# Gelu and gate of a pair made together on ScalarE, and 136 in place of 256 candidate sums per head, in a hybrid decoder layer

## The chip, the cores and the metric

The kernel runs on one core of one Trainium2 chip. The metric is the device time of one execution, in microseconds. The median of three runs of the kernel before is 3860.48 us (3854.18 to 3860.61).

## What is computed

One layer over 1024 prompt tokens and 8 x 4 sample tokens: a sparse attention and a retention side by side, then the retrieval of experts (PEER), which most of the time goes into. Cut to that:

```python
v1, i1 = lax.top_k(s1, 16)          # per token and head (8 heads), from 128 scores
v2, i2 = lax.top_k(s2, 16)
cand = v1[..., :, None] + v2[..., None, :]        # 16 x 16 sums
cid  = i1[..., :, None] * 128 + i2[..., None, :]
sv, si = lax.top_k(cand, 16)                      # the 16 best sums
eid  = take_along_axis(cid, si)
gate = softmax(sv)
hval = einsum('thkd,td->thk', u_emb[eid], xb)     # rows of 1024 floats, gathered
coef = gate * gelu(hval)
y    = einsum('thk,thkd->td', coef, v_emb[eid])   # the other half of the gathered rows
```

All is float32. Per token 8 x 16 = 128 experts are fetched, each a row of 2048 floats (its u and its v side by side).

## The kernel before

**Tiles and stages.** The input projection of all nine tiles comes first (eight tiles of 128 prompt tokens, and the sample tile, number 8, with 32). Then every tile has a front (retention, indexer scores, the choice of 256 keys by 32 rounds of `topk`, attention), a back (output projection `out`, `add`, `norm`, queries, keys, and the choice of experts: `top`, `cand`, `best`, `gexp`, `pick`) and a ring. The front of one tile, the back of an earlier one and the ring of a still earlier one run at the same time.

**The ring.** The 128 experts of a tile are 128 slots, taken in pairs (`PAIR` = 2), 64 units a tile and 16 for the sample tile. The buffer `ring` has 8 slots (`RING`), each 128 partitions by 2048 floats. GpSimd (the `unit` of the POOL program, L1838 in its helper) gathers one slot with an indirect DMA, 128 rows of 8 KB; it waits for `row_used`, which TensorE sends when the slot of eight rows before is used up. VectorE's `unit` (L1484) waits for the slot's landing and makes the dot product of each token with its u row, into `hv`, and after the second of a pair tells `hval_ready`. ScalarE's `unit` makes the gelu of the two (L1755). VectorE then multiplies with the gates (`weigh_pair`, L1475), but not at once: the product of pair k-1 stands in the unit of pair k, between its first and its second dot. ScalarE's `spread_pair` writes the two weights as diagonals (`diag`, 4 buffers, L1747), again for pair k-1 in the unit of pair k, ahead of the gelu of pair k. TensorE's `sums` (L1030) multiplies the diagonals with the v rows into `yacc` and frees the slots. The last pair of a tile has no next unit, so a step `drain` makes its product and its diagonals.

**The choice of experts.** `cand` (L1215 by its helper `tt`) writes the 256 sums of each head, `best` takes the 16 highest of them for two heads a step (`top16`: MAX8 L1412, FIND_INDEX8 L1416, MATCH_REPLACE8 L1414, then MAX8 and FIND_INDEX8 again), and `pick` turns each place among the 256 into the two key numbers and the row number `eid`, by the place's upper and lower 4 bits.

**The order.** Each engine runs a fixed list. `make_schedule()` writes it before the run: it simulates two clocks, "P" for TensorE and "D" for VectorE, with a cost for every step, an `arrival` for the rows of a pair (2.62 us a row in the plan, a slot being free 3.4 us after its sums), and, of the steps that could begin within 0.4 us of the first one possible, it takes the one with the smallest due number. The due numbers are not changed by what has happened: unit k of tile t has 400 t + 6.25 k; the steps of a front and of a back are spread over 400 and 360 in proportion to their costs. The other engines follow the same list. ScalarE's list in particular is in order: what stands behind `unit` there (the evictions of PSUM for TensorE) waits with it.

## Time and profile before

| | |
|---|---|
| median of three runs | 3860.48 us |
| the profiled execution | 3870.04 us, its span 3868.2 us |
| TensorE (matmul) busy | 3178.7 us, 82% of the span |
| TensorE (weight load) busy | 1543.8 us, 40% |
| VectorE (DVE) busy | 2674.1 us, 69% |
| ScalarE (ACT) busy | 993.7 us, 26% |
| GpSimd (POOL) busy | 1237.8 us, 32% |
| mean granted TensorE clock | 0.93 of full speed |
| moved by DMA | 1245.72 MB, mean 322 GB/s; 1128.34 MB of it by the gathers' queue |
| chain that ended last | TensorE 44%, DMA 26%, VectorE 24%, "issue" 3% |

The profile is of one execution. A group of instructions is shown with its line, engine and operation, what it writes and reads, how often it ran, its busy time and the mean of one, and then how long its engine had been idle just ahead of it and which engine ended that idle time. A wait is given as who waited for whom. Windows cut the span into stretches.

### The profile page before, as it was taken

The numbers are of one execution on the slowest core, as the hardware profiler recorded it, in microseconds if no ns is written. First come the engines' busy times: TensorE is split into PE (matmuls) and PEld (weight loads), VectorE is DVE, ScalarE is ACT, GpSimd is POOL, SyncE is SP. The second block draws the span as 40 slices with busy tenths as digits, with TensorE's granted clock in tenths as the row PEclk, the third lists the DMA queues.
The fourth block names the chain that finished last, engine by engine and source line by source line (L and its number), as shares of the span: only waits on it lengthen the run. The fifth ranks groups of instructions, "written<-read, shape, count | busy, mean of one in ns | idle before, by whom it ended". The sixth has DMA issues, their size and how long they took to land.

```text
span 3868.2 us, 31404 instructions
## 1 busy us (share of the span) xinstructions
PE 3178.7 (82%) x9551; PEld 1543.8 (40%) x9551; DVE 2674.1 (69%) x6543; ACT 993.7 (26%) x2512; POOL 1237.8 (32%) x1084
## 2 busy tenths in 40 slices
PE   5999864988798879887987898689887389879776
PEld 2444253443354325433543453245433144334321
DVE  1222138888868778978888888988856998434655
ACT  1111122152134214421432153115222022311211
POOL 0000001444444434443443344234342124333443
PEclk9999977999999999998999899899999699889999
DMA  4111133999999999999999999889998179988998
GB/s 170 57 66 50 54 116 134 391 417 397 392 404 407 415 370 369 394 399 361 397 400 368 364 385 408 341 341 384 356 394 340 70 297 420 392 338 343 414 421 341
DMA packets 190425, 1245.72 MB, mean 322 GB/s; under 512 B 22704, under 2 KB 27184, under 8 KB 50672
## 3 DMA queue, kind: packets, MB, share of 16 engines
q0 software_dynamic: 155520, 1128.34, 72.4%
q1 hardware_dynamic: 34736, 115.37, 7.9%
q8 instruction: 77, 1.26, 0.1%
q14 instruction: 92, 0.75, 0.1%
HBM read 1220.50 MB, written 22.46 MB: 321 GB/s over the span
## 4 chain that ended last, share of the span: by engine, by line
PE 44%; DMA 26%; DVE 24%; issue 3%; ACT 1%; SPq 1%; POOL 1%; DVEq 0%; ACTq 0%; POOLq 0%
PE yacc L1030 23%; DMA weights<-in_uv,eid 19%; PE bank L857 11%; DVE weights L1484 7%; DVE kv L1346 3%; DVE tiny L1345 3%; PE bank L993 3%; DMA weights<-in_w_out 2%; PE bank L967 2%; DVE weights L1416 1%; DVE weights L1215 1%; DVE weights L1412 1%; DMA kv<-in_cache_ik,gi 1%; POOL weights L1838 1%; ACT diag L1747 1%
## 5 line engine op out<-in xcount | busy, mean ns | idle before, releaser
L1030 PE MATMUL yacc<-weights,diag 128*128 128x512 f32 (+1 forms) x4224 | 2002.5, 624 | 364.7 <-ACT diag L1747 363.4
L1838 POOL DMA_INDIRECT weights<-in_uv,eid x1056 | 1210.5, 1146 | 2578.1 <-PE yacc L1030 1875.8
L1484 DVE CUSTOM_DVE_ANT_0 weights<-weights,xn 128x1024 f32<-128x1024 f32 x1056 | 1290.2, 1224 | 597.5 <-DMA weights<-in_uv,eid 585.8
L1030 PEld LDWEIGHTS yacc<-weights,diag 128*128 128x128 f32 (+1 forms) x4224 | 802.5, 196 | 1453.6 <-issue 909.3
L1747 ACT ACTIVATE diag<-main,coef 128x128 f32<-128x128 f32 x1024 | 356.7, 394 | 1450.8 <-DVE coef L1475 1381.1
L1345 DVE MAX8 tiny<-kv 128x8 f32<-128x384 f32 (+6 forms) x224 | 245.0, 1094 | 3.0
L1755 ACT ACTIVATE gl<-hv 128x2 f32<-128x2 f32 x528 | 107.1, 203 | 530.6 <-DVE hv L1484 529.9
L1346 DVE MATCH_REPLACE8 kv<-tiny,kv 128x384 f32<-128x384 f32 (+6 forms) x224 | 241.6, 1079 | 0.0
L967 PE MATMUL bank<-weights 128*128 128x512 f32 (+1 forms) x288 | 158.4, 687 | 87.0 <-DMA weights<-in_w_out 85.8
L857 PE MATMUL bank<-weights 128*128 128x512 f32 (+3 forms) x560 | 229.6, 572 | 0.0
L857 PE MATMUL bank<-weights,mid 128*128 128x512 f32 (+1 forms) x448 | 183.2, 570 | 0.0
L857 PEld LDWEIGHTS bank<-weights 128*128 128x128 f32 (+1 forms) x560 | 97.4, 175 | 130.2 <-issue 125.4
L993 PEld LDWEIGHTS bank<-weights 128*128 128x128 f32 x1152 | 133.9, 192 | 16.0 <-issue 15.6
L1250 DVE TENSOR_TENSOR weights<-Hb,weights 128x80 f32<-128x80 f32 (+5 forms) x15 | 5.8, 387 | 190.6 <-ACT tinya L1637 190.3
L993 PE MATMUL bank<-weights 128*128 128x128 f32 (+1 forms) x1152 | 134.1, 275 | 0.8 <-ACT weights L1708 0.8
L967 PEld LDWEIGHTS bank<-weights 128*128 128x128 f32 (+1 forms) x288 | 56.7, 206 | 175.9 <-issue 173.9
L1416 DVE FIND_INDEX8 weights<-weights 128x8 uint32<-128x128 f32 (+1 forms) x396 | 125.4, 328 | 0.0
L857 PEld LDWEIGHTS bank<-weights,mid 128*128 128x128 f32 x448 | 84.8, 190 | 96.7 <-issue 91.8
L1412 DVE MAX8 weights<-weights 128x8 f32<-128x128 f32 (+1 forms) x396 | 112.6, 325 | 3.0 <-ACT weights L1732 1.6
L1250 DVE TENSOR_TENSOR weights<-spare,weights 128x80 f32<-128x80 f32 (+2 forms) x12 | 4.7, 389 | 142.2 <-ACT tinya L1637 141.9
L1475 DVE TENSOR_TENSOR coef<-gl,gate 128x2 f32<-128x2 f32 x528 | 82.3, 156 | 15.0 <-ACT gl L1755 14.6
L921 PEld LDWEIGHTS bank<-kv,mid 128*128 128x128 f32 x576 | 75.6, 198 | 35.0 <-issue 20.9
(240 smaller groups left out, 2309.8 us busy)
## 6 DMA issues: line engine op xcount, KB each, us to landing
weights<-in_w_out SPq DMA_DIRECT2D x72, 512.0 KB, 7.8
weights<-in_uv,eid POOLq DMA_INDIRECT x1056, 9.8
Hb<-h_scratch SPq DMA_DIRECT2D x8, 1700.0 KB, 10.7
weights<-in_w_in SPq DMA_DIRECT2D x6, 2048.0 KB, 18.8
h_scratch<-Hb SPq DMA_DIRECT2D x4, 1700.0 KB, 5.5
h_scratch<-spare SPq DMA_DIRECT2D x4, 1700.0 KB, 5.5
nw<-in_wffn SPq DMA_DIRECT2D x9, 512.0 KB, 6.4
nw<-in_wfin SPq DMA_DIRECT2D x9, 512.0 KB, 14.3
```

Of the source, the lines that this page charges most:

```text
L857: mm = nc.tensor.matmul(b[0:R, 0:w], xT[t % 2][:, k, 0:R], win[:, k, 512 * n:512 * n + w], start=(k == 0), stop=(k == KC - 1))
L967: mm = nc.tensor.matmul(b[0:R, :], mixT[:, k, 0:R], wout_sb[i % 2][:, 512 * (k - k2):512 * (k - k2 + 1)], start=(k == 0), stop=(k == KC - 1))
L993: mm = nc.tensor.matmul(b[:, (h % 4) * R:(h % 4 + 1) * R], wq_sb[:, k, h * P:(h + 1) * P], nT[:, k, 0:R], start=(k == 0), stop=(k == KC - 1))
L1030: mm = nc.tensor.matmul(yacc[0:W, 512 * j:512 * (j + 1)], diag[:, n % 4, 0:W], ring[:, n % RING, D + 512 * j:D + 512 * (j + 1)], start=Fal ...
L1345: link(V.max(tiny[0:R, 40:48], a))
L1346: link(V.match_replace(a, tiny[0:R, 40:48], a, CHOSEN))
L1412: ins = V.max(vals[:, half], a)
L1416: ins = V.max_index(idxs[:, half], vals[:, half], a)
L1484: ins = V.tensor_tensor_reduce(u, u, xn[:, t % 2, :], 1.0, 0.0, ALU.mult, ALU.add, hv[:, n % RING:n % RING + 1])
L1747: A.activation(diag[:, n % 4, 0:W], select[:, 0:W], ACT.Copy, scale=coef[:, n % RING:n % RING + 1]).then_inc(diag_ready, 1)
L1755: A.activation(gl[:, c:c + PAIR], hv[:, c:c + PAIR], ACT.Gelu).then_inc(gelu_ready, 1)
L1838: pool.indirect_dma_start(dst, None, table, bass.IndirectOffsetOnAxis(ap=ids, axis=0)).then_inc(s, 16)
```

## The change

Three things.

1. **Gelu and gate in one place.** `weigh_pair` and both `drain` steps go. ScalarE's `unit` for pair k now makes the gelu of pair k, waits for its own result, makes the two products with the gates itself (a Copy of one column with the gate as scale, twice), waits for these, and writes the two diagonals of the same pair k. VectorE's `unit` holds the two dots alone.
2. **136 sums.** `cand` writes per head the 16 sums of the best first key with all 16 second keys, and the 15 x 8 sums of the other first keys with the 8 best second keys (`CAND` = 136). `best` searches 136 columns, and the first step of `pick` has three small operations more, since the place now reads differently.
3. **The plan's costs** follow: `cand` 1.7 for 2.8, `best` 3.5 for 4.6, first `pick` 1.6 for 0.9, a unit 2.64 for 2.82, no `drain`; the weights of pair k are ready 1.2 after its own dots, where they were ready during the next unit. The due rule, the constants of rows, latency and nearness are as they were, and so is the front.

```diff
+CAND = PK + (PK - 1) * PK // 2
...
-    steps += [Step("cand", t, 0, "D", 2.8 * n / PH, 0, 0.3)]
-    steps += [Step("best", t, i, "D", 4.6, 0, 0.3) for i in range(n // 2)]
+    steps += [Step("cand", t, 0, "D", 1.7 * n / PH, 0, 0.3)]
+    steps += [Step("best", t, i, "D", 3.5, 0, 0.3) for i in range(n // 2)]
...
-    steps += [Step("pick", t, i, "D", (0.9, 2.3, 2.3, 2.3, 2.3, 2.3, 2.3, 1.6)[i] * n / PH, 0, 0.3) for i in range(8)]
+    steps += [Step("pick", t, i, "D", (1.6, 2.3, 2.3, 2.3, 2.3, 2.3, 2.3, 1.6)[i] * n / PH, 0, 0.3) for i in range(8)]
...
-        if t in chosen and drained == t:
+        if t in chosen:
...
-        if drained < t:
-            yield "D", dotted[drained, units(drained) - 1] + 0.8, -1e9, "drain"
...
-            clock["D"] = start + PAIR * 1.32 + (0.18 if k else 0)
-            dotted[t, k] = clock["D"]
-            if k:
-                weighed[t, k - 1] = clock["D"] - 1.3
+            clock["D"] = start + PAIR * 1.32
+            weighed[t, k] = clock["D"] + 1.2
...
-                tt(c4, v4[:, :, 0, :, None].broadcast_to((P, nh, PK, PK)), v4[:, :, 1, None, :].broadcast_to((P, nh, PK, PK)), ALU.add)
+                V.tensor_tensor(c3[:, :, 0:PK], v4[:, :, 0, 0:1].broadcast_to((P, nh, PK)), v4[:, :, 1, :], ALU.add)
+                tt(c4, v4[:, :, 0, 1:PK, None].broadcast_to((P, nh, PK - 1, PK // 2)),
+                   v4[:, :, 1, None, 0:PK // 2].broadcast_to((P, nh, PK - 1, PK // 2)), ALU.add)
...
-                top16([(sv[:, h, :], si[:, h, :], keys_sb[:, 256 * h:256 * (h + 1)]) for h in (2 * i, 2 * i + 1)])
+                top16([(sv[:, h, :], si[:, h, :], keys_sb[:, CAND * h:CAND * (h + 1)]) for h in (2 * i, 2 * i + 1)])
...
-                    link(V.tensor_scalar(ab[:, 0, 0:n], siv[:, 0:n], 4, None, ALU.logical_shift_right))
-                    link(V.tensor_scalar(ab[:, 1, 0:n], siv[:, 0:n], 15, None, ALU.bitwise_and))
+                    link(V.tensor_scalar(ab[:, 0, 0:n], siv[:, 0:n], 3, None, ALU.logical_shift_right))
+                    link(V.tensor_scalar(ab[:, 1, 0:n], siv[:, 0:n], 7, None, ALU.bitwise_and))
                     link(V.tensor_copy(abf[:, :, 0:n], ab[:, :, 0:n]))
+                    link(V.tensor_scalar(pick[:, 0, 0:n], abf[:, 0, 0:n], 1.0, 8.0, ALU.is_equal, ALU.mult))
+                    link(V.tensor_scalar(abf[:, 0, 0:n], abf[:, 0, 0:n], -1.0, 0.0, ALU.add, ALU.max))
+                    tt(abf[:, 1, 0:n], abf[:, 1, 0:n], pick[:, 0, 0:n], ALU.add)
...
-                dve.wait_ge(gelu_ready, n + 1)
-                V.tensor_tensor(coef[:, c:c + PAIR], gl[:, c:c + PAIR], gates[:, PAIR * k:PAIR * (k + 1)], ALU.mult).then_inc(coef_ready, 1)
...
-                    if k and s == PAIR * k:
-                        weigh_pair(t, k - 1)
                 ins.then_inc(hval_ready, 1)
...
+                act.wait_ge(hval_ready, n0 // PAIR + 1)
+                A.activation(gl[:, c:c + PAIR], hv[:, c:c + PAIR], ACT.Gelu).then_inc(gelu_ready, 1)
+                act.wait_ge(gelu_ready, n0 // PAIR + 1)
+                for s in range(PAIR):
+                    ins = A.activation(coef[:, c + s:c + s + 1], gl[:, c + s:c + s + 1], ACT.Copy,
+                                       scale=gates[:, PAIR * k + s:PAIR * k + s + 1])
+                ins.then_inc(coef_ready, 1)
+                act.wait_ge(coef_ready, n0 // PAIR + 1)
+                for n in range(n0, n0 + PAIR):
                     if n >= 4:
                         act.wait_ge(row_used, n - 3)
                     A.activation(diag[:, n % 4, 0:W], select[:, 0:W], ACT.Copy, scale=coef[:, n % RING:n % RING + 1]).then_inc(diag_ready, 1)
-
-            def unit(t, k):
-                if k:
-                    spread_pair(t, k - 1)
-                n = SLOTS // PAIR * t + k
-                c = n * PAIR % RING
-                act.wait_ge(hval_ready, n + 1)
-                A.activation(gl[:, c:c + PAIR], hv[:, c:c + PAIR], ACT.Gelu).then_inc(gelu_ready, 1)
```

## Rows read from the trace of the kernel before

**Rows 1.** View by windows: busy (and count) per engine, granted clock, DMA share, GB/s.

```profile
650.00:900.00 250.00, 213.13 (x636) 105.17 (x635) 205.94 (x585) 81.40 (x193) 104.32 (x91) 0.94 0.99 401
900.00:1300.00 400.00, 343.25 (x976) 164.10 (x975) 329.01 (x803) 119.49 (x303) 177.16 (x148) 0.95 0.99 404
1300.00:2500.00 1200.00, 1025.00 (x3055) 508.73 (x3053) 1019.01 (x2441) 365.35 (x899) 479.00 (x412) 0.95 0.95 382
2500.00:2976.00 476.00, 412.24 (x1408) 206.85 (x1409) 352.21 (x829) 140.40 (x337) 181.32 (x156) 0.94 0.93 367
2976.00:3056.00 80.00, 2.81 (x14) 1.21 (x12) 78.81 (x53) 2.69 (x6) 0.94 (x1) 0.53 0.16 68
3056.00:3156.00 100.00, 81.30 (x294) 42.49 (x294) 98.41 (x125) 23.87 (x62) 25.57 (x25) 0.93 0.70 261
3156.00:3860.00 704.00, 578.63 (x1604) 247.13 (x1602) 393.34 (x966) 148.47 (x438) 268.87 (x248) 0.93 0.94 380
```

**Rows 2.** The page: the busiest groups of instructions, busy us, mean ns, idle before.

```profile
L1747 ACT ACTIVATE diag<-main,coef 128x128 f32<-128x128 f32 x1024 | 356.7, 394 | 1450.8 <-DVE coef L1475 1381.1
...
L1755 ACT ACTIVATE gl<-hv 128x2 f32<-128x2 f32 x528 | 107.1, 203 | 530.6 <-DVE hv L1484 529.9
...
L1475 DVE TENSOR_TENSOR coef<-gl,gate 128x2 f32<-128x2 f32 x528 | 82.3, 156 | 15.0 <-ACT gl L1755 14.6
```

**Rows 3.** Waits in 900 to 2500: who waited for whom, us in total, times, longest.

```profile
POOL weights L1838 <- PE yacc L1030: 911.7, 481, 23.6
ACT diag L1747 <- DVE coef L1475: 746.5, 242, 16.1
...
PE yacc L1030 <- ACT diag L1747: 155.7, 102, 12.4
...
PE bank L967 <- DMA weights<-in_w_out: 40.0, 7, 12.6
```

**Rows 4.** Line L1838, 1300 to 2500: the gathers, counted, and their landing.

```profile
L1838 POOL DMA_INDIRECT weights<-in_uv,eid x412: 932/938/2894, 1301.2 to 2495.7; - x138
...
DMA to landing us min/median/max: 5.3/9.7/15.7
```

**Rows 5.** Timeline: one pair's dots, gelu, gate product and diagonals, 1406 to 1413.

```profile
1407.50 0.08 DVE L1484 DVE_READ_ACCUMULATOR2_ANT hv<- 128x1 f32 x1
...
1407.61 0.20 ACT L1755 ACTIVATE gl<-hv 128x2 f32<-128x2 f32 x1 [3.40 <-DVE hv L1484]
...
1412.21 0.15 DVE L1475 TENSOR_TENSOR coef<-gl,gate 128x2 f32<-128x2 f32 x1
...
1412.40 0.69 ACT L1747 ACTIVATE diag<-main,coef 128x128 f32<-128x128 f32 x2 [4.58 <-DVE coef L1475]
```

**Rows 6.** Groups by shape, whole run: searches of 128 and 256 columns, the sums.

```profile
L1416 DVE FIND_INDEX8 weights<-weights 128x8 uint32<-128x128 f32 x264 | 71.9, 284 | 0.0
...
L1215 DVE TENSOR_TENSOR weights<-weights 128x2048 f32<-128x2048 f32 x24 | 55.0, 2292 | 0.5
L1416 DVE FIND_INDEX8 weights<-weights 128x8 uint32<-128x256 f32 x132 | 53.5, 417 | 0.0
```

**Rows 7.** Groups by shape, VectorE, 3000 to 3868: the same additions, 512 wide.

```profile
L1215 DVE TENSOR_TENSOR weights<-weights 128x512 f32<-128x512 f32 x3 | 2.1, 715 | 0.1
```

**Rows 8.** Groups by shape, ScalarE: diagonals of the sample tile, 32 wide.

```profile
L1747 ACT ACTIVATE diag<-dec,coef 128x32 f32<-128x32 f32 x32 | 8.5, 313 | 37.9 <-DVE coef L1475 37.9
```

**Rows 9.** Timeline, VectorE: the end of tile 0's choice, ahead of the first gather.

```profile
648.32 0.29 DVE L1467 TENSOR_TENSOR gate<-gate,tiny 128x128 f32<-128x128 f32 x1
```

**Rows 10.** Timeline, POOL: the first gather behind the starved stretch.

```profile
3061.68 0.94 POOL L1838 DMA_INDIRECT weights<-in_uv,eid  x1 [84.69 <-PE yacc L1030]
```

**Rows 11.** Groups by line, 2976 to 3056: what VectorE did meanwhile.

```profile
L1345 DVE MAX8 tiny<-kv 32x8 f32<-32x2080 f32 x17 | 39.4, 2316 | 0.6
```

**Rows 12.** Line L1484, 2887.2 to 3056: dots of tile 6 up to then.

```profile
L1484 DVE CUSTOM_DVE_ANT_0 weights<-weights,xn x23: 1218/1225/1227, 2887.3 to 3055.8; 128x1024 f32<-128x1024 f32 x23
```

**Rows 13.** Groups by shape, 620 to 650: a one-input operation over 128 columns.

```profile
L1445 DVE TENSOR_SCALAR weights<-weights 128x128 uint32<-128x128 uint32 x1 | 0.2, 227 | 0.0
```

More of the change, by code:

```diff
@@ L361, in make_schedule @@
     chosen, keyed, mixed, seeded, finished, kept = {}, {}, {}, {}, {}, {}
-    dotted, weighed, summed = {}, {}, {}
-    dot, pair, drained = (0, 0), (0, 0), 0
+    weighed, summed = {}, {}
+    dot, pair = (0, 0), (0, 0)
     def arrival(t, k):
@@ L1737, in gate_exps, with unit @@
                 A.activation(g, g, ACT.Exp).then_inc(gate_exp, 1)
-            def spread_pair(t, k):
+            def unit(t, k):
                 select = ident if t < TILES else fold
                 W = P if t < TILES else NS
-                act.wait_ge(coef_ready, SLOTS // PAIR * t + k + 1)
-                for s in range(PAIR * k, PAIR * k + PAIR):
-                    n = SLOTS * t + s
+                gates = gate[:, t % 2].rearrange("p h k -> p (h k)")
+                n0 = SLOTS * t + PAIR * k
+                c = n0 % RING
+                act.wait_ge(hval_ready, n0 // PAIR + 1)
[7 more added lines that the diff above has]
+                for n in range(n0, n0 + PAIR):
                     if n >= 4:
```

19 lines of the change are left out of this document (4 added, 15 removed).

## The prediction

> **What bounds the kernel now.** I read the windows first [rows 1]. From the first gather to the last (650 to 3860) the DMA engines are near their limit: their share is 0.99 in the first tile and a half, 0.95 between 1300 and 2500, 0.93 after that, and falls to 0.16 and 0.70 in one place, around 3000. What could be gained at most is the time in which they stand: (1 - share) times length gives 2.5 + 4 + 60 + 33 = 100 us up to 2976, 67 + 30 = 97 us from 2976 to 3156, and 42 us behind it, 239 us in all. TensorE (86% busy up to 2976) and VectorE (some 83%) have little room either, ScalarE has much (30%).
>
> Why do the DMA engines stand while there are rows left to fetch? GpSimd issues a gather when a slot comes free, and it waits for the sums of TensorE, 912 us in the 1600 from 900 to 2500 [rows 3]. So the ring of 8 slots is a loop, and its length sets the pace. In 1300 to 2500 a gather was issued every 1200 / 412 = 2.91 us [rows 1, 4], so a slot goes round in 8 x 2.91 = 23.3 us. Of these 9.7 us (median) are between issue and landing [rows 4]. The rest is in the kernel's hands. The largest piece is seen in the timeline of one pair [rows 5]: its dots are done at 1407.58 and its gelu at 1407.81, but the product with the gates comes at 1412.21, behind the first dot of the next pair, and the diagonals begin at 1412.40. That is 4.8 us from the dots to the diagonals, 4.4 of it waiting for a row of the next pair to land and be multiplied. It is a circle: a slot that could be freed waits for a row that needs free slots. ScalarE's wait for the product is the second largest in the list, 746.5 us [rows 3], and TensorE waits 155.7 us for diagonals, 102 times.
>
> The stretch around 3000 is another thing. GpSimd waits 84.7 us for one slot [rows 10], while VectorE does 17 rounds of the sample tile's `topk` in a row, 2.3 us for MAX8 and as much for MATCH_REPLACE8 [rows 11], and TensorE does 3 us of work in 80 [rows 1]. 11 pairs of tile 6 had their dots before it (23 dots less the last, at 3055.8) [rows 12]. The due numbers say why: unit k of tile 6 has 2400 + 6.25 k, the rounds of `topk` start near 2372 and lie some 5.4 apart (from the costs of the front). Pair 11 has 2469, which is passed by round 18. These are numbers of order, not times.
>
> **The change, part by part.**
>
> *VectorE, gate products.* 528 products of 0.156 us go [rows 2], 64 a tile: 10.0 us a tile. Their waits for the gelu (15 us in all) go too.
>
> *VectorE, searches.* A search of 256 columns takes 0.417, one of 128 takes 0.284 [rows 6], so 1.04 ns a column, and 136 columns save 0.125 us. MAX8 and MATCH_REPLACE8 I take alike. 5 searches for each of 8 heads: 5.0 us a tile.
>
> *VectorE, sums and places.* 2048 sums take 2.292 and 512 take 0.715 [rows 6, 7]: 1.03 ns each and 0.19 fixed. The new form is 960 sums (1.18) and one more operation of 128 (0.29, by the product of that size in rows 9): 0.82 us less. Three small operations more cost 0.29 + 2 x 0.227 [rows 9, 13] = 0.74. Together nothing. VectorE is relieved of 10.0 + 5.0 + 0.1 = 15.1 us a tile, some 125 us over 8 1/4 tiles. Only where VectorE sets the pace is this time gained. For tile 0's choice it is: nothing can be gathered until `pick` has ended at 648.6 [rows 9], so the run starts 5 us earlier. From 3056 to 3156 VectorE is 98% busy [rows 1], with 27 gathers, thus 13 pairs: 2 us. For the rest it is counted with the loop.
>
> *ScalarE, two products more per pair.* No row shows a Copy of one column with a scale from memory. The gelu of two columns without one takes 0.203 [rows 2], the diagonal of 32 columns with one 0.313 and that of 128 columns 0.394 [rows 2, 8], so between 0.20 and 0.31; the two diagonals differ by 0.84 ns a column, which gives 0.287 at one column. I take 0.29. Two of them, 0.58 a pair, 306 us over the run: ScalarE goes from 26% to about 34% of the span and bounds nothing. Their place matters more than their sum.
>
> *The loop.* From the dots to the first diagonal there will be 0.03 to the gelu, 0.20 for it, 0.58, and two waits of ScalarE for itself. A wait of an engine for itself isn't in these rows; VectorE's product follows the accumulator at once and ScalarE's diagonal the product within 0.04 [rows 5], and I take 0.1 each, from 0.04 to 0.3. In all 1.0 us in place of 4.8, so 3.8 us less of 23.3. By this alone the loop would allow a row every 19.5 / 8 = 2.44 us, and the first window shows no more than 250 / 91 = 2.75 (its other transfers included). So the mean of the loop ceases to bound, and DMA does.
>
> It doesn't all arrive. In the loop there are bursts that stay: TensorE stands 40 us for the weights of the output projection, up to 12.6 us at once [rows 3], and attends to attention pieces between sums; VectorE does rounds of `topk` between dots. A slot freed 3.8 us earlier covers the short ones, not a stop of 12 us. Of the 100 us of standing DMA up to 2976 I take 60% back, 60 us; the least is what VectorE's relief alone would give (about 20), the most is all 100. Behind 3156 the standing time comes from longer stops of TensorE for transfers of the sample tile, and I take a third of 42, 14 us (0 to 42). The plan has the sums of pair k earlier too, so TensorE's list doesn't hold them back by itself.
>
> *The starved stretch.* Neither `topk` nor a due number is changed, so if the same pair stands ready when the rounds begin, the same 17 rounds run. I take 0, with 5.4 us more or less for each pair that is done more or fewer at that point (6.25 / 5.4 = 1.15 rounds of 4.7 us).
>
> *What ScalarE's list then holds.* Its unit k now waits for `row_used` of pair k-2, where it waited for that of pair k-3, and evictions of PSUM stand behind it. They come some 0.6 us later behind each unit. Who waits for them is TensorE and, for scores and keys, VectorE. ScalarE is idle 70% of the time, so most of it is hidden; the cost is part of the 40% that I left out.
>
> *The sum.* 60 + 14 + 5 + 2 + 0 = 81 us. The profiled execution took 3870.0, so 3789; it is 9.6 us above the median of the three runs, so 3779 there. I say **3780 us**, 2.1% faster.
>
> A rule speaks against this. The Trainium skill (ScalarE: Activation LUTs, Rules for kernel authors) says to use VectorE, not ScalarE, for `add` and `mul`. Here the row agrees on the price: 0.58 for the pair in place of 0.156. By that rule the product would stay on VectorE and merely be moved up: the loop would be 0.4 us of 19.5 shorter than the one that is made, but VectorE would be relieved of 125 - 82 = 43 us instead of 125, and would wait for the gelu. The skill also has the other side (Perfetto Trace Analysis, Optimizing Scalar/DVE Operations): where VectorE is saturated, moving some work to ScalarE may make sense. My sum goes by the rows alone.
>
> **The rivals.**
>
> *A small gain: TensorE's list holds the sums.* For: TensorE waited for diagonals only 102 times in 900 to 2500, with 800 us of pairs [rows 3], so most diagonals lay ready before their sums, and earlier ones would lie longer. Against: the plan moves the sums forward as well. Then only VectorE's relief and short stalls count: a quarter of 125 us, and the 5 of the start: 3860 - 36 = 3824.
>
> *Slower: the order puts the rounds of `topk` further ahead.* The greedy plan is run anew, and with cheaper units the ring may have done more pairs of tile 6 when the sample tile's rounds begin. Each pair more lengthens the uninterrupted run by 5.4 us. At k = 23 all 32 rounds run at once: 15 rounds more, 70 us. For: the run in rows 10 to 12 shows how brutal the rule is. Against: front and ring are relieved alike and shift together. It decides from the point where the lengthening is over what else is gained: with the small gain of 36 us from 7 pairs more on. At its end 3860 + 70 - 36 = 3894.
>
> *A larger gain.* The burst stops are covered too and the starved stretch starts with fewer pairs done: all 100 and 42, and 20 of the stretch, 3860 - 169 = 3691.
>
> **How the numbers follow.** About 0.2% (8 us) is what a measurement of this kernel can tell from none. The forecast has 0.55 and by itself 3745 to 3815; the small gain 0.18; the larger one 0.07; effects that cancel within 0.2% 0.07; the slower one 0.13. So faster 0.80, same 0.07, slower 0.13. The range reaches from 3715, half way into the larger gain, to 3850, past the small gain; it leaves out some 0.2.
>
> **What would show it.** Right, if from a pair's last dot to its diagonal there is 1.0 us, if the DMA share in 1300 to 2500 is 0.98 (from 0.95), if GpSimd's wait near 3000 is still one of some 80 us, and if ScalarE is near 34%. If the chain is short but the diagonals wait for TensorE as long as they did before the change, it is the small gain. If the first windows are better and the wait near 3000 is far over 85 us, it is the order. I would be wrong altogether if DMA had the same share and yet fewer bytes a second, or if VectorE or TensorE now waited for evictions that stand behind the unit.

## The result, and the profile after

The changed kernel takes 3802.31 us (median of four, 3798.79 to 3804.18) where the kernel before takes 3860.55: 0.9844 of it, with a 95% interval of 0.9829 to 0.9860. That is 58 us less; 81 less was forecast, and 3780. The profiled execution has a span of 3802.3 us against 3868.2.

By windows, the columns as in [rows 1]. The stretch in which the ring starves now lies at 2938 to 3032:

```profile
650.00:900.00 250.00, 218.33 (x652) 107.14 (x653) 199.89 (x537) 103.88 (x289) 104.45 (x94) 0.95 1.01 420
900.00:1300.00 400.00, 339.96 (x989) 164.10 (x988) 321.07 (x734) 156.88 (x456) 173.73 (x149) 0.97 0.99 406
1300.00:2500.00 1200.00, 1031.61 (x3105) 518.76 (x3104) 1023.07 (x2297) 471.49 (x1331) 488.87 (x419) 0.94 0.97 391
2500.00:2938.00 438.00, 393.21 (x1377) 201.56 (x1375) 318.06 (x717) 175.10 (x467) 174.74 (x152) 0.95 0.94 375
2938.00:3032.00 94.00, 14.93 (x73) 11.65 (x74) 92.12 (x81) 4.45 (x13) 2.44 (x2) 0.55 0.15 60
3032.00:3132.00 100.00, 87.62 (x286) 44.66 (x286) 91.15 (x150) 34.21 (x96) 34.01 (x28) 0.88 0.76 289
3132.00:3795.00 663.00, 538.95 (x1504) 225.43 (x1502) 355.33 (x772) 192.48 (x642) 258.77 (x236) 0.95 0.95 387
```

Beside [rows 1]: in the first window the DMA share went from 0.99 to 1.01, and what was moved from 401 to 420 GB/s; in 1300 to 2500 from 0.95 to 0.97 and from 382 to 391 (0.98 was forecast). The starved stretch, in which GpSimd waits for one slot, is still there and longer.

The groups on ScalarE (of the page):

```profile
L1733 ACT ACTIVATE gl<-hv 128x2 f32<-128x2 f32 x528 | 107.1, 203 | 1522.2 <-DVE hv L1476 1521.2
L1743 ACT ACTIVATE diag<-main,coef 128x128 f32<-128x128 f32 x1024 | 359.0, 394 | 156.6 <-PE yacc L1023 140.7
L1736 ACT ACTIVATE coef<-gl,gate 128x1 f32<-128x1 f32 x1056 | 253.4, 287 | 17.3
```

The products with the gates, 1056 of them, take 0.287 us each, as was worked out from the diagonals [rows 2, 8]. The two of a pair overlap in the records and take 0.48 us together (below), so ScalarE's busy time grew by 257 us, not by 306, from 26% to 33% of the span (1250.8 us). The gelu's line now carries 1522 us of waiting for the dots, which only says that ScalarE has nothing to do until they are made; the diagonals, which in [rows 2] waited 1381 us for a product of VectorE, now wait 141 us, for TensorE.

One pair in the timeline (start, us, engine, line), beside [rows 5]:

```profile
1402.42 0.08 DVE L1476 DVE_READ_ACCUMULATOR2_ANT hv<- 128x1 f32 x1
...
1402.54 0.20 ACT L1733 ACTIVATE gl<-hv 128x2 f32<-128x2 f32 x1 [4.41 <-DVE hv L1476]
1402.77 0.48 ACT L1736 ACTIVATE coef<-gl,gate 128x1 f32<-128x1 f32 x2
...
1403.29 0.69 ACT L1743 ACTIVATE diag<-main,coef 128x128 f32<-128x128 f32 x2
```

From the end of the dots at 1402.50 to the diagonals at 1403.29 there are 0.79 us, where there were 4.8 in the pair of [rows 5]. ScalarE's waits for itself cost 0.03 to 0.04 each. These are two single pairs. Over the 256 pairs of tiles 1 to 4, the time from the end of the last dot to the first diagonal went from a median of 3.72 us (mean 4.22) to one of 0.78 (mean 1.29): 2.9 us less and not 3.8, since the pair of [rows 5] was one of the longer ones.

The waits in 900 to 2500 (us, times, longest), beside [rows 3]:

```profile
POOL weights L1823 <- PE yacc L1023: 907.9, 490, 24.0
ACT gl L1733 <- DVE hv L1476: 755.9, 233, 10.0
...
PE yacc L1023 <- ACT diag L1743: 115.0, 80, 8.8
PE bank L960 <- DMA weights<-in_w_out: 78.4, 8, 14.2
ACT diag L1743 <- PE yacc L1023: 74.9, 26, 12.7
```

TensorE waits 115 us for diagonals, 41 less than before, but 78.4 us for the weights of the output projection, 38 more. These transfers aren't slower: on both pages their median from issue to landing is 7.8 us. They are issued late. One of the long waits, first SyncE's issues (SPq) and then TensorE:

```profile
1357.08 0.34 SPq L691 DMA_DIRECT2D out_y_p<-nw  x1
...
1365.49 0.33 SPq L790 DMA_DIRECT2D nw<-in_wffn  x1
1365.86 1.15 SPq L708 DMA_DIRECT2D weights<-in_w_out  x2
```

```profile
1355.47 3.60 PE L960 MATMUL bank<-weights 128*128 128x512 f32 x8
1372.35 2.90 PE L960 MATMUL bank<-weights 128*128 128x512 f32 x3 [13.29 <-DMA weights<-in_w_out]
```

TensorE is through with the first two blocks of weights at 1359. SyncE's list has the store of an earlier tile's output first, then a wait for this store to land (8 us), then `nw`, and only then the next blocks. The kernel before has the same sequence. There TensorE stood 12 to 13 us in this way at the first two tiles in 900 to 2500; at the next two it had sums to do meanwhile, and stood 4.6 and 4.7 us for their diagonals. Now it stands 12.6 to 14.2 us at all five.

Line L1823 in 1300 to 2500, beside [rows 4]:

```profile
L1823 POOL DMA_INDIRECT weights<-in_uv,eid x419: 934/940/3050, 1299.4 to 2498.2; - x140
...
DMA to landing us min/median/max: 5.3/10.4/19.6
```

419 gathers instead of 412 in 1200 us: 2.86 us a row for 2.91, and a loop of 22.9 us for 23.3. The time from issue to landing grew from 9.7 to 10.4 (median): a part of what the chain gave up is spent between issue and landing. The whole loop can be counted slot by slot. The means over the 512 slots of tiles 1 to 4, in us, of this kernel and of three of the experiments below (the third column starts with the dot, so it has the dot's own 1.22 in it):

| kernel | issue to landing | landing to dot | dot to diagonal | diagonal to sums | sums to the slot's next issue | loop |
|---|---|---|---|---|---|---|
| before | 9.80 | 1.72 | 6.49 | 2.74 | 2.34 | 23.1 |
| after | 11.07 | 2.26 | 3.53 | 3.36 | 2.29 | 22.5 |
| old order | 10.97 | 1.91 | 3.35 | 4.34 | 2.30 | 22.9 |
| product on VectorE, at once | 10.54 | 3.79 | 2.93 | 3.29 | 2.28 | 22.8 |
| 6 Copies more | 10.22 | 2.58 | 4.87 | 3.00 | 2.33 | 23.0 |

Between dot and diagonal there are 3.0 us less, and the loop is 0.6 us shorter. The rest came back as 1.3 us more from issue to landing, 0.5 more in front of the dot and 0.6 more in front of the sums.

The searches and sums, by shape, beside [rows 6]:

```profile
L1409 DVE FIND_INDEX8 weights<-weights 128x8 uint32<-128x136 f32 x132 | 37.1, 293 | 0.0
...
L1405 DVE MAX8 weights<-weights 128x8 f32<-128x136 f32 x132 | 32.8, 290 | 0.5
...
L1407 DVE MATCH_REPLACE8 weights<-weights 128x136 f32<-128x136 f32 x66 | 18.2, 283 | 0.0
...
L1208 DVE TENSOR_TENSOR weights<-weights 128x960 f32<-128x960 f32 x8 | 9.2, 1150 | 0.0
```

0.293 for 0.417 and 1.150 for the large part of the sums: as worked out, to 0.03 us. Yet VectorE's busy time on the page fell by 78.4 us (2674.1 to 2595.7), not by 125. The durations of its instructions do sum to 120 us less, but neighbouring records overlap, and a product of 0.156 us took some 0.07 us of time of its own.

To see where the 66 us of the two profiles lie, I count the gathers (128 a tile) and take the time from the first gather of a tile to the first of the next; for the sample tile to its last sums. All in us, each from one profiled execution; the two rows of the changed kernel show by how much a column differs from one execution to the next:

| kernel | first gather | tile 0 | tiles 1-4 | tile 5 | tile 6 | tile 7 | sample |
|---|---|---|---|---|---|---|---|
| before | 649.6 | 346.8 | 1475.2 | 407.2 | 513.8 | 371.2 | 94.9 |
| after | 645.6 | 333.5 | 1440.0 | 390.4 | 503.7 | 381.8 | 98.1 |
| after, once more | 645.3 | 334.7 | 1443.3 | 389.1 | 503.1 | 382.9 | 98.4 |
| ScalarE part alone | 649.7 | 332.7 | 1437.7 | 391.8 | 499.7 | 382.0 | 98.5 |
| 136 sums alone | 645.4 | 341.4 | 1476.2 | 406.6 | 516.4 | 359.3 | 98.5 |
| old order | 647.9 | 338.2 | 1463.0 | 400.7 | 519.4 | 366.7 | 98.6 |
| product on VectorE, at once | 645.6 | 337.8 | 1459.9 | 390.8 | 509.4 | 381.8 | 98.6 |
| 2 Copies more | 644.9 | 334.8 | 1447.2 | 392.1 | 503.9 | 382.3 | 98.4 |
| 4 Copies more | 644.3 | 335.3 | 1459.6 | 389.6 | 504.4 | 382.0 | 98.3 |
| 6 Copies more | 646.5 | 338.3 | 1469.9 | 394.0 | 507.2 | 387.9 | 97.6 |
| sums listed first | 646.4 | 333.3 | 1442.7 | 392.1 | 496.3 | 374.8 | 98.6 |
| topk spread, 8.5 | 644.6 | 333.7 | 1444.9 | 392.1 | 433.9 | 424.0 | 95.7 |
| topk spread, 6.5 | 645.5 | 333.0 | 1442.4 | 391.8 | 457.4 | 403.6 | 98.7 |
| topk spread, 7.5 | 646.5 | 333.1 | 1443.3 | 390.4 | 438.4 | 412.2 | 98.1 |

So the change gains 4 at the start, 13 in tile 0, 35 in tiles 1 to 4, 17 in tile 5 and 10 in tile 6: 79 in all. It gives 14 back in tile 7 and the sample tile. (The profiled execution of the kernel before is 10 us above its median, that of the changed kernel 2, so the profiles differ by 66 and the medians by 58.)

### The profile page after: what moved, and what is told of

It is laid out like the page before. It is cut to its first block, busy times and chain, and to the rows that moved or that the text cites. A ratio compares the mean times of both kernels' runs of the same rounds, so it can differ in the third digit from the quotient of the medians.

```text
span 3802.3 us, 31960 instructions
## 1 busy us (share of the span) xinstructions
PE 3148.6 (83%) x9551; PEld 1542.0 (41%) x9551; DVE 2595.7 (68%) x6051; ACT 1250.8 (33%) x3568; POOL 1240.7 (33%) x1084
## 3 DMA queue, kind: packets, MB, share of 16 engines
q0 software_dynamic: 155520, 1128.34, 72.8%
## 4 chain that ended last, share of the span: by engine, by line
PE 47%; DMA 25%; DVE 21%; issue 2%; ACT 2%; SPq 1%; POOL 1%; ACTq 0%; DVEq 0%; POOLq 0%
PE yacc L1023 24%; DMA weights<-in_uv,eid 20%; PE bank L850 11%; DVE weights L1476 6%; DVE kv L1339 4%; DVE tiny L1338 3%; PE bank L986 3%; PE bank L960 2%; DMA weights<-in_w_out 2%; DMA out_y_p<-nw 1%; PE bank L936 1%; PE bank L914 1%; DVE weights L1208 1%; POOL weights L1823 1%; SPq L715 1%
## 5 line engine op out<-in xcount | busy, mean ns | idle before, releaser
L1023 PE MATMUL yacc<-weights,diag 128*128 128x512 f32 (+1 forms) x4224 | 1961.0, 613 | 234.9 <-ACT diag L1743 234.3
L1823 POOL DMA_INDIRECT weights<-in_uv,eid x1056 | 1212.8, 1148 | 2503.5 <-PE yacc L1023 1797.1
L1476 DVE CUSTOM_DVE_ANT_0 weights<-weights,xn 128x1024 f32<-128x1024 f32 x1056 | 1274.8, 1225 | 598.0 <-DMA weights<-in_uv,eid 584.8
L1023 PEld LDWEIGHTS yacc<-weights,diag 128*128 128x128 f32 (+1 forms) x4224 | 791.4, 193 | 1295.4 <-issue 901.6
L1736 ACT ACTIVATE coef<-gl,gate 128x1 f32<-128x1 f32 x1056 | 253.4, 287 | 17.3
L850 PEld LDWEIGHTS bank<-weights 128*128 128x128 f32 (+1 forms) x560 | 97.6, 175 | 130.6 <-issue 125.8
L986 PEld LDWEIGHTS bank<-weights 128*128 128x128 f32 x1152 | 142.2, 203 | 17.6 <-issue 12.0
L986 PE MATMUL bank<-weights 128*128 128x128 f32 (+1 forms) x1152 | 143.1, 286 | 3.5 <-ACT weights L1695 3.5
L1409 DVE FIND_INDEX8 weights<-weights 128x8 uint32<-128x128 f32 (+1 forms) x396 | 109.1, 288 | 0.0
L1405 DVE MAX8 weights<-weights 128x8 f32<-128x128 f32 (+1 forms) x396 | 96.1, 284 | 2.0 <-ACT weights L1719 0.8
L974 PE MATMUL bank<-main,xn 128*128 128x128 f32 (+1 forms) x72 | 13.8, 355 | 96.5 <-DVE xn L1392 96.5
## 6 DMA issues: line engine op xcount, KB each, us to landing
weights<-in_uv,eid POOLq DMA_INDIRECT x1056, 11.6
```

The costliest lines, as they stand in the source:

```text
L850: mm = nc.tensor.matmul(b[0:R, 0:w], xT[t % 2][:, k, 0:R], win[:, k, 512 * n:512 * n + w], start=(k == 0), stop=(k == KC - 1))
L986: mm = nc.tensor.matmul(b[:, (h % 4) * R:(h % 4 + 1) * R], wq_sb[:, k, h * P:(h + 1) * P], nT[:, k, 0:R], start=(k == 0), stop=(k == KC - 1))
L1023: mm = nc.tensor.matmul(yacc[0:W, 512 * j:512 * (j + 1)], diag[:, n % 4, 0:W], ring[:, n % RING, D + 512 * j:D + 512 * (j + 1)], start=Fal ...
L1409: ins = V.max_index(idxs[:, half], vals[:, half], a)
L1476: ins = V.tensor_tensor_reduce(u, u, xn[:, t % 2, :], 1.0, 0.0, ALU.mult, ALU.add, hv[:, n % RING:n % RING + 1])
L1736: ins = A.activation(coef[:, c + s:c + s + 1], gl[:, c + s:c + s + 1], ACT.Copy, scale=gates[:, PAIR * k + s:PAIR * k + s + 1])
```

## The experiments

Two theories to begin with. L: the loop of a slot is shorter, because the product no longer waits for a row of the next pair. V: VectorE is relieved of 125 us. And beside them the question from the rival of the small gain: do the instructions do it, or the order in which TensorE's list now has them?

### One part alone: the ScalarE part, and the 136 sums

The first is the changed kernel with the old choice of experts and its costs:

```diff
-    steps += [Step("best", t, i, "D", 3.5, 0, 0.3) for i in range(n // 2)]
+    steps += [Step("best", t, i, "D", 4.6, 0, 0.3) for i in range(n // 2)]
...
-                top16([(sv[:, h, :], si[:, h, :], keys_sb[:, CAND * h:CAND * (h + 1)]) for h in (2 * i, 2 * i + 1)])
+                top16([(sv[:, h, :], si[:, h, :], keys_sb[:, 256 * h:256 * (h + 1)]) for h in (2 * i, 2 * i + 1)])
```

> Only the gelu and the gate products are moved together on ScalarE (with the plan's costs for that); the choice of experts keeps its 256 sums. The change as a whole gave 0.9844 of the kernel before (-58 us). Theory L (what counts is that a slot's loop is shorter): nearly all of it is here, -48 to -55 us, ratio about 0.987. Theory V (what counts is VectorE's relief of 125 us): 82 of 125 us of relief are here, so two thirds, -38 us, ratio 0.990. In both: from a pair's last dot to its diagonal 1.0 us.

Measured: 3800.89 us, 0.9828 of the kernel before (0.9796 to 0.9860). The whole gain is in this part (more than either theory gave it, but theory L is the nearer); by the intervals it can't be told from the whole change.

The second is the kernel before with the new choice of experts and its costs, `weigh_pair` and `drain` as they were:

```diff
-    steps += [Step("best", t, i, "D", 4.6, 0, 0.3) for i in range(n // 2)]
+    steps += [Step("best", t, i, "D", 3.5, 0, 0.3) for i in range(n // 2)]
...
-                top16([(sv[:, h, :], si[:, h, :], keys_sb[:, 256 * h:256 * (h + 1)]) for h in (2 * i, 2 * i + 1)])
+                top16([(sv[:, h, :], si[:, h, :], keys_sb[:, CAND * h:CAND * (h + 1)]) for h in (2 * i, 2 * i + 1)])
```

> Only the 136 sums with their searches and the plan's costs for them; the gate products stay on VectorE inside the next pair's unit. Theory L: the start 5 us earlier and little else, -5 to -10 us, ratio 0.998. Theory V: 43 of 125 us of relief, a third of the gain, -20 us, ratio 0.995.

Measured: 3858.06 us, 0.9989 (0.9973 to 1.0005), which is no change that can be told. The first gather comes 4 us earlier, at 645.4, and tiles 1 to 4 take what they took (1476.2 for 1475.2). The waits in 900 to 2500 are close to those of the kernel before [rows 3], and far from the 115 us of the changed kernel:

```profile
ACT diag L1754 <- DVE coef L1482: 696.9, 243, 13.9
...
PE yacc L1031 <- ACT diag L1754: 166.9, 108, 12.4
```

So this relief of VectorE buys nothing in the ring that can be told. By busy time the two parts relieve VectorE alike: it is busy 2636.4 us here and 2635.4 us with the ScalarE part alone, 38 and 39 us less than before (43 and 82 were expected). One part has all the gain and the other none, so theory V falls for both, and the question is what else in the ScalarE part does it.

### The new instructions in the old order

The changed kernel, with `back_steps` and `make_schedule` of the kernel before:

```diff
-            clock["D"] = start + PAIR * 1.32
-            weighed[t, k] = clock["D"] + 1.2
+            clock["D"] = start + PAIR * 1.32 + (0.18 if k else 0)
+            dotted[t, k] = clock["D"]
+            if k:
+                weighed[t, k - 1] = clock["D"] - 1.3
```

> All instructions of the changed kernel, but listed in the order that the plan of the kernel before gives (sums of pair k after the first dot of pair k+1 at the earliest). If TensorE's list holds the sums back, as in the rival of the small gain, the diagonals lie ready and wait, and the time is 3825 to 3845. If the order matters little, it is 3800 to 3810. Between dots and diagonals 1.0 us, between diagonals and sums 1 to 3 us more than in the changed kernel.

Measured: 3849.69 us, 0.9967 (0.9950 to 0.9984). Of 1.56% only 0.33% is left, 12 us for 58. That is slower still than the theory of the list that holds the sums back had it (3825 to 3845). The chain from dots to diagonals is as short as in the changed kernel, but the diagonals now wait. In the timeline of TensorE and ScalarE:

```profile
1402.39 0.69 ACT L1751 ACTIVATE diag<-main,coef 128x128 f32<-128x128 f32 x2
...
1404.30 7.03 PE L1031 MATMUL yacc<-weights,diag 128*128 128x512 f32 x16
...
1408.87 0.69 ACT L1751 ACTIVATE diag<-main,coef 128x128 f32<-128x128 f32 x2
...
1412.89 7.03 PE L1031 MATMUL yacc<-weights,diag 128*128 128x512 f32 x16
```

The diagonals of two pairs begin at 1402.39 and 1408.87. The sums from 1404.30 on are those of two pairs, first of an earlier one and then, from 1407.74, of the first pair here, 5.3 us behind its diagonals. The sums of the second begin at 1412.89, behind a piece of other work. Over tiles 1 to 4 (the table of the loop above) the mean from dot to diagonal went from 6.49 (before) to 3.35 and the mean from diagonal to sums from 2.74 to 4.34 (in the changed kernel 3.36). Half of the 3.1 us that the chain gave up is lost again in front of TensorE. TensorE's waits in 900 to 2500:

```profile
PE yacc L1031 <- ACT diag L1751: 111.2, 81, 10.9
PE bank L968 <- DMA weights<-in_w_out: 72.3, 9, 13.8
```

They are like those of the changed kernel (115.0 and 78.4). It isn't that TensorE waits more; it works down its list with the slots freed later. The two parts go together: earlier diagonals are worth 12 us in the old order, and the order that knows of them some 46 more. What the new order would be worth with the old instructions wasn't run.

This kernel also answers a rival that the prediction doesn't name, TensorE's clock. TensorE is busy 30 us less in the changed kernel (3178.7 to 3148.6) for the same 9551 matmuls; those of the sums take 613 ns in the mean and 624 before, and the mean granted clock of the executions went from 0.931 to 0.935 of full speed. In the old order TensorE is busy as little (3149.0 us, 615 ns), and yet the time is 47 us longer than in the changed kernel. So these 30 us don't make the difference by themselves.

### The product on VectorE, but at once

The changed kernel and its order, with the pair's product on VectorE right behind its own second dot:

```diff
                 ins.then_inc(hval_ready, 1)
+                dve.wait_ge(gelu_ready, n + 1)
+                V.tensor_tensor(coef[:, c:c + PAIR], gl[:, c:c + PAIR], gates[:, PAIR * k:PAIR * (k + 1)], ALU.mult).then_inc(coef_ready, 1)
...
-                for s in range(PAIR):
-                    ins = A.activation(coef[:, c + s:c + s + 1], gl[:, c + s:c + s + 1], ACT.Copy,
-                                       scale=gates[:, PAIR * k + s:PAIR * k + s + 1])
```

> As the changed kernel, with the order unchanged, but the gate product of pair k on VectorE, as one operation behind the pair's own second dot, for which VectorE waits until ScalarE has made the gelu. The loop is as short as in the changed kernel or 0.4 us shorter, but VectorE keeps its 82 us of products and stands some 0.4 us per pair for the gelu (0.03 + 0.20 + the signal), 210 us in all. Theory L: 3800 to 3815, about as the changed kernel. Theory V: VectorE has 290 us more than in the changed kernel, and the time is above that of the kernel before, 3870 to 3920.

Measured: 3834.71 us, 0.9913 (0.9884 to 0.9941). By the ratios (0.9844 and 0.9913, each to the kernel before as it ran beside it) this is some 27 us over the changed kernel and 34 under the kernel before. Both expectations missed, one on each side. VectorE's wait for the gelu in 900 to 2500, and its busy time in 1300 to 2500 (the third pair of numbers):

```profile
DVE coef L1482 <- ACT gl L1737: 129.1, 280, 8.1
```

```profile
1300.00:2500.00 1200.00, 1019.89 (x3076) 512.71 (x3075) 1037.62 (x2487) 368.89 (x906) 476.08 (x415) 0.95 0.96 386
```

VectorE waits for the gelu 129 us of 1600 (8%) and is busy 1038 us of 1200 (86%), together some 94% of the time, before any wait for a row. The time from dot to diagonal is the shortest of all (2.93 us in the mean, 3.53 in the changed kernel), and yet a landed row waits 3.79 us for its dot, where it waits 2.26 in the changed kernel. So the time that VectorE stands for the gelu does reach the loop. Near 85% busy (1019 us of 1200, by [rows 1]) a relief of 38 us bought nothing; near 94% occupied, 71 us more of busy time (2667.2 for 2595.7) and 233 us of waits for the gelu in the whole run cost 27. A second cause isn't excluded: the order of this kernel is that of the changed one, whose plan knows neither the product nor the wait on VectorE, and the old order has shown that a plan which doesn't fit costs up to 46 us.

The Trainium skill (ScalarE: Activation LUTs, Rules for kernel authors) has a `mul` on VectorE rather than on ScalarE, for its time per element. The trace agrees on the price of the operation (0.156 us for 0.48). In this place the kernel with the product on VectorE is the slower one all the same: with its wait for the gelu, 0.44 us a pair, the product holds VectorE for 0.60 us.

### The chain made longer again

Two, four and six more Copies of one column per pair, into a buffer that nobody reads:

```diff
+                for s in range(6):
+                    ins = A.activation(waste[:, s:s + 1], gl[:, c:c + 1], ACT.Copy, scale=gates[:, PAIR * k:PAIR * k + 1])
                 ins.then_inc(coef_ready, 1)
```

> The changed kernel with two more Copies of one column per pair on ScalarE, between the gate products and the diagonals, into a buffer that nobody reads (0.57 us more from dots to diagonals). If the loop's length still sets part of the pace, 3 us of it having been worth some 60, 0.57 costs 8 to 12 us: 3810 to 3815. If DMA and bursts alone set it now, 0 to 3 us: 3802 to 3805.

> Four more Copies of one column per pair (1.15 us more from dots to diagonals). Two gave some 2 to 11 us, six gave 35 to 44. If it grows evenly, 16 to 26 us over the changed kernel; if there is a bend between 0.6 and 1.7 us (slack in the loop, used up), 5 to 15 us.

> The same with six more Copies (1.72 us more from dots to diagonals, ScalarE at some 57%). If the loop sets part of the pace, 25 to 40 us: 3827 to 3842. If not, below 10 us. If ScalarE's list is what matters (evictions behind the unit), more than three times what the two Copies cost, and TensorE's waits for evictions grow.

Beside the four Copies the changed kernel itself ran again on the same chip:

> The changed kernel itself, to stand beside the others on this chip: 0.984 of the kernel before, 3800 to 3810.

Measured: the changed kernel 0.9842 (0.9827 to 0.9858, 3807.09 us on this chip); with two Copies 0.9849 (0.9824 to 0.9875), with four 0.9891 (0.9871 to 0.9910), with six 0.9934 (0.9910 to 0.9958). Of 3862 us these are 3, 19 and 36 us over the changed kernel. In the profiles tiles 1 to 4 take 1440.0 (1443.3), 1447.2, 1459.6 and 1469.9.

The expectations had the length of the chain wrong. Copies that follow each other overlap in the records, so each adds 0.19 us and not 0.287: from a pair's last dot to its first diagonal the median is 0.78, 1.15, 1.52 and 1.90 us, so six Copies add 1.12 us and not 1.72 (1.36 in the mean). A us more from dots to diagonals thus costs some 26 to 32 us in the run. The first step is too small against its interval to say whether there is a bend. Of the 1.3 us more between dot and diagonal (4.87 for 3.53), 0.5 reach the loop in tiles 1 to 4; issue to landing takes 0.85 less again. With six Copies ScalarE is busy nearly half of the span, and TensorE's waits in 900 to 2500 are:

```profile
PE 3173.2 (82%) x9551; PEld 1541.4 (40%) x9551; DVE 2595.1 (67%) x6051; ACT 1831.3 (48%) x6736; POOL 1255.8 (33%) x1084
```

```profile
PE yacc L1024 <- ACT diag L1746: 136.2, 89, 9.9
...
PE bank L961 <- DMA weights<-in_w_out: 72.5, 7, 13.6
```

TensorE waits 136 us for diagonals, 21 more than in the changed kernel, and 6 less for the output weights. But the third expectation, that of ScalarE's list, isn't excluded by this: six Copies cost far more than three times what two cost, and in 900 to 2500 the waits for ScalarE's other results grow too, TensorE's from 13 to 19 us and VectorE's from 8 to 22. Tiles 1 to 4 take 27 to 30 us more. So the loop still sets part of the pace, and how much of the price is the loop's and how much that of the work behind the unit in ScalarE's list isn't separated.

### The starved stretch

Why does it last 85 us in the kernel before? Its timeline at the end of the stretch (a row of VectorE, of ScalarE, of TensorE):

```profile
3056.98 0.15 DVE L1475 TENSOR_TENSOR coef<-gl,gate 128x2 f32<-128x2 f32 x1
...
3057.17 0.70 ACT L1747 ACTIVATE diag<-main,coef 128x128 f32<-128x128 f32 x2 [77.43 <-DVE coef L1475]
...
3057.62 4.64 PE L1030 MATMUL yacc<-weights,diag 128*128 128x512 f32 x5 [78.51 <-ACT diag L1747]
```

The product L1475 of a pair whose dots were long done stood in VectorE's list behind the next pair's first dot, and with that behind the rounds of `topk`; ScalarE waited 77.4 us for it and TensorE 78.5 us for the diagonals. The changed kernel has no such product, and yet:

```profile
3015.05 1.29 DVE L1392 SCALAR_TENSOR_TENSOR xn<-h,tiny,nw 128x1024 f32<-128x1024 f32 x1
...
3016.39 1.97 PE L974 MATMUL bank<-main,xn 128*128 128x128 f32 x8 [80.30 <-DVE xn L1392]
...
3028.20 0.94 POOL L1823 DMA_INDIRECT weights<-in_uv,eid  x1 [93.64 <-PE yacc L1023]
```

TensorE waits 80.3 us, now for the normed rows of tile 7 (`xn`, L1392), which VectorE makes behind the same rounds, and the sums of tile 6 stand behind that in TensorE's list. GpSimd waits 93.6 us for a slot. 18 rounds ran in it instead of 17.

The order had moved as the slower rival said. 26 dots of tile 6 come before the stretch where there were 22, so two pairs more, and between that dot and the next there are 21 rounds instead of 19: two pairs at 5.4 us foretell 11 us, and GpSimd's wait is 9 longer. With the ScalarE part alone it is five pairs more (32 dots) and 24 rounds between two dots, but GpSimd's wait is 83.3 us. So the rounds in a row follow the pairs, and the wait for a slot doesn't follow them alone.

Two kernels were tried on this. The first adds a rule to the plan: a unit is listed only when the sums of the pair two before it are.

```diff
-            if at is not None:
+            if at is not None and all(n < 0 or n in summed for n in range(SLOTS * t + PAIR * k - 4, SLOTS * t + PAIR * k - 2)):
```

> The changed kernel with one rule more in the plan: a unit is listed only when the sums of the pair two before it are listed, so that ScalarE's wait for row_used (141 us in all) doesn't stand ahead of work that TensorE needs first. If this wait costs, 3785 to 3795; if it is hidden, 3798 to 3808.

Measured: 3792.65 us, 0.9796 (0.9770 to 0.9821), some 18 us less than the changed kernel. The number lies in the range of the first theory, but not for its reason. By the table, tiles 1 to 4 take 1442.7 (1440.0 and 1443.3), and tiles 6 and 7 take 7 us less each. And in 900 to 2500 ScalarE still waits 72.8 us for TensorE, where it waited 74.9, so the rule hardly touched that wait there and doesn't test its price. In 2800 to 3200:

```profile
POOL weights L1823 <- PE yacc L1023: 237.0, 75, 74.0
...
PE yacc L1023 <- ACT diag L1743: 86.4, 10, 67.6
```

The longest wait of GpSimd is 74.0 instead of 93.6 us. The reason given for this kernel is thus not shown. Where the gain lies, the list around the rounds has another order: 14 rounds run in the wait instead of 18.

The second, on top of it, spreads the rounds. Round r of the sample tile's `topk` gets the due number 2480 + 8.5 r, and the steps behind the rounds 1.5 more each:

```diff
+        if steps[0].entry == ("load", TILES, 0):
+            rounds = [j for j, e in enumerate(steps) if e.entry[0] == "topk"]
+            first = rounds[0]
+            for j in range(first, len(steps)):
+                r = sum(1 for i in rounds if i <= j) - 1
+                self.due[j] = 2480 + 8.5 * r + (0 if j <= rounds[-1] else (1.5) * (j - rounds[-1]))
```

> As the kernel with the sums listed first, and with the due numbers of the sample tile's topk rounds set to 2480 + 8.5 per round (and 1.5 per step behind them), so that rounds and units of tile 6 alternate and the ring doesn't starve. If the starved stretch (94 us in which GpSimd waits for one slot) is lost time, the DMA engines get some 60 us back: 3740 to 3765. If it is only where VectorE's work and the sample tile's long chain show, that work is late elsewhere, tile 7 becomes longer, and the gain is 10 to 25 us: 3777 to 3792.

Measured: 3778.37 us, 0.9763 (0.9738 to 0.9789), as the second theory had it. GpSimd has no long wait any more:

```profile
POOL weights L1829 <- PE yacc L1029: 1776.2, 907, 23.4
```

Tile 6 takes 433.9 us instead of 503.7, which is 70 us back, 7 of them the first kernel's; most of what the stretch had cost. Tile 7 takes 424.0 instead of 381.8. The last line of a choice of experts (nine times; the last of them is the sample tile's), in the changed kernel and in this one:

```profile
L1466 DVE TENSOR_TENSOR gate<-gate,tiny x9: 192/292/293, 644.4 to 3585.5; 128x128 f32<-128x128 f32 x8, 128x32 f32<-128x32 f32 x1
```

```profile
L1472 DVE TENSOR_TENSOR gate<-gate,tiny x9: 192/292/293, 643.4 to 3672.8; 128x128 f32<-128x128 f32 x8, 128x32 f32<-128x32 f32 x1
```

The sample tile's choice ends at 3673 instead of 3586, and its first gather follows at once, at 3673.2. So the stretch was lost time, but of the 62 us won in tile 6 against the first kernel tile 7 takes 49, and the sample tile's own long chain, which the rounds are part of, ends 87 us later. Two kernels more ask for the balance, with 6.5 and 7.5 in place of 8.5 (the first number and the spacing of the steps behind the rounds change a little too, as the expectations say):

> As the kernel with the spread topk rounds, with due numbers 2480 + 6.5 per round and 0.5 per step behind them: the sample tile's choice ends some 40 us earlier than with 8.5, so that its ring no longer waits for it, but the ring of tile 6 has less time beside the rounds. If the spread kernel was held by the late choice of the sample tile (3673, where its ring then began at once), this one is faster than it, 3760 to 3775. If the rounds beside the ring cost what they save, 3780 to 3792.

> The same with 2500 + 7.5 per round and the steps behind them all at the last one's number: between the two. 3765 to 3780 by the first theory, 3778 to 3790 by the second.

Measured: 3783.40 us, 0.9786 (0.9770 to 0.9803), and 3772.75 us, 0.9756 (0.9741 to 0.9771). In the latter:

```profile
L1472 DVE TENSOR_TENSOR gate<-gate,tiny x9: 192/293/293, 645.3 to 3648.4; 128x128 f32<-128x128 f32 x8, 128x32 f32<-128x32 f32 x1
```

The choice ends at 3648 and the sample tile's first gather comes at 3663.9, so the ring isn't held by it. The first theory's numbers hold for 7.5 and fail for 6.5. There the choice ends at 3622, 52 us ahead of the first gather (3674), but the rounds take the ring's time again (tile 6 457.4). With 7.5 it is the fastest of the kernels here, 2.4% under the kernel before; from 8.5 it can't be told apart by the intervals.

The kernels also say what tile 7 is. From its first gather to the end of the sample tile's choice there are 220 us before (3613 - 3393), 272 in the changed kernel, and 352, 397 and 424 with 6.5, 7.5 and 8.5. Tile 7 takes 371, 382, 404, 412 and 424. The further the ring runs ahead of the sample tile, the longer tile 7 takes. The likely reason is that more of the sample tile's work, and of the transfers that it waits for, falls between the sums of tile 7; no run tests it by itself.

## Why the prediction was right, and where its steps were off

It forecast 3780, the run gave 3802, in the range; faster was right. By its steps:

**The chain, 4.8 to 1.0 us**: it became 0.79 in one pair and 0.78 in the median, and the price of a product, 0.287, was met. What was too large is the 4.8: it was read from one pair, and the median was 3.72. So 2.9 us were taken out and not 3.8.

**60 us up to 2976, 5 at the start.** The first gather of tile 6 comes 69.3 us earlier (2878.8 to 2809.5), 4 of these at the start: 65 against 60. Right in size, but partly by luck: 60% of the standing time was a guess, and the mechanism behind it was given too simply. "The plan has the sums of pair k earlier too, so TensorE's list doesn't hold them back by itself" stood there as an aside. The old order shows that it is the larger part: without it the same chain is worth 12 us in the whole run. The rival of the small gain described just that mechanism; it was met by the plan's new costs.

**"So the mean of the loop ceases to bound."** This step was wrong. A us of chain costs 26 to 32 us with the Copies. The loop in 1300 to 2500 still takes 22.9 us, and not 19.5. The forecast took the other pieces of the loop as fixed, but they take up most of what one piece gives: of 3.0 us in tiles 1 to 4, 1.3 went to issue to landing, 0.5 to the wait for the dot and 0.6 to the wait of the diagonals for TensorE. And TensorE's wait for the weights of the output projection in 900 to 2500 went from 40 to 78 us. That took the place of a wait removed: 41 us less for diagonals, 38 more for these weights, whose transfers stand in SyncE's list behind the store of an earlier tile. It was named among the bursts that stay, at its old size.

**VectorE's relief.** Its 125 us agree with the sum of the durations (120 us less), but VectorE's busy time fell by 78 us only, because the records overlap. The term "the least is what VectorE's relief alone would give (about 20)" was too high for the searches and sums: measured 0.1%, with an interval from 0.3% down to none, and 4 us of it at the start. VectorE "some 83%" busy up to 2976 should be 82% by the same rows; nothing rests on it. That more work for VectorE counts is seen near 94% occupied, in the kernel with the product on it at once, though there the plan didn't fit either.

**Behind the stretch, 14 us.** This is the term that was mis-sized. Tile 6 as a whole gained 10, tile 7 and the sample tile lost 14. The forecast took the standing time there as something a shorter loop fills; but the ring came 79 us earlier to tile 7, and the end of the sample tile's choice only 27, so more of that tile's work was left for the time of tile 7. The spread kernels go the same way with larger steps. Had this term been -4 instead of 14, the sum would have been 63, and the two profiled executions differ by 66.

**The starved stretch, 0 and 5.4 us per pair.** It became 93.6 from 84.7, and one round more ran in it. The rule itself held here: two pairs more were done, and 11 us more by 5.4 us a pair stand against 9 measured. That the rounds of `topk` with their due numbers are the cause is shown by the spread. What the prediction didn't see is who holds the ring during the rounds: before the change a product in VectorE's list, after it TensorE's wait for another tile's normed rows. The slower rival stood on the same rule; what it said of the order came true, with two pairs more where it needed seven.

**The rival of the small gain.** It argued from "102 times in 900 to 2500, with 800 us of pairs". No row has these 800 us; the 1600 us hold some 280 pairs (560 gathers of GpSimd in [rows 1]), so TensorE waited for the diagonals of more than a third of them.

**ScalarE's list.** Its wait for TensorE grew from 68 to 141 us, and what TensorE and VectorE wait for its other results in 900 to 2500 grew from 14 to 21 us. The sign of being wrong altogether that was named for this, waits for evictions behind the unit, is there, but small. What ScalarE's wait costs in the steady part stays open; the kernel made for it left the wait as it was there and gained elsewhere.

What stays open: how much of the 0.69% between the product on VectorE and that on ScalarE is its wait for the gelu, how much its own time and how much the plan that doesn't know of either; what the new order would give without the shorter chain; and why tile 7 grows as the ring runs ahead of it.

## What to carry to other kernels

Where several engines pass a buffer round, count its loop before the engines' shares, and look for a step that stands in a list behind something that needs the buffer itself: here 0.156 us of work behind a row of the next pair held the diagonals back by some 3 us. Don't count what is taken out of one piece as gain of the loop: here a fifth of it arrived (0.6 of 3.0 us), and the rest became waiting in the other pieces, above all from issue to landing. When such a chain is shortened, the lists of the engines behind it have to be written anew, or most of the gain stays in front of them. And when a hole in one resource is closed, ask what ends next before its length is counted as gain: 62 us won in tile 6 left 14 in the whole run.

## What the runs showed that I had not expected

The DMA share hides a difference. In the first window it is 0.99 and 1.01 in the two kernels [rows 1], but 401 and 420 GB/s; the median from issue to landing of all gathers, on the page, went from 9.8 to 11.6 us. In that window 4.9 gathers are in flight in the mean where there were 3.8, and the engines, called busy in both, moved 5% more. And VectorE, busy for 69% of the span, could be relieved of 38 us without an effect in the ring that can be told.
